# A state-space layer: the skip term moves from a diagonal matmul to an addition on VectorE

**Trace summary.** How to read it: one execution, slowest core, us unless ns; L and a number is a source line. 1 busy time by engine, 2 the same in 40 slices (tenths; PEclk the granted TensorE clock), 3 DMA queues, 4 the chain that set the end, 5 groups by cost and what they waited for, 6 DMA issues and landing times.

```text
span 2324.5 us, 30007 instructions
## 1 busy us (share of the span) xinstructions
PE 2139.9 (92%) x11393; PEld 1118.6 (48%) x11394; DVE 751.1 (32%) x1836; ACT 468.0 (20%) x930; POOL 65.3 (3%) x79
## 2 busy tenths in 40 slices
PE   5999997989999998999989996999889998999998
PEld 4844454343333333333333333844455445787873
DVE  1596233122222222222211223232212353988100
ACT  1011101111111111111110111131112115898100
POOL 0000000000000000000000000000000000222000
PEclk8999997999999999999999997999999999999999
DMA  9645556859999999999996799435133323232241
GB/s 343 223 163 181 208 197 266 352 209 418 418 418 418 418 418 382 418 417 418 418 383 261 318 418 380 142 114 201 62 143 134 124 92 134 73 108 75 100 166 43
DMA packets 158854, 591.29 MB, mean 254 GB/s; under 512 B 5323, under 2 KB 6927, under 8 KB 125887
## 3 DMA queue, kind: packets, MB, share of 16 engines
q1 hardware_dynamic: 152512, 573.08, 63.0%
q0 software_dynamic: 4384, 16.40, 2.0%
q10 hardware_dynamic: 1887, 0.81, 0.1%
HBM read 589.23 MB, written 1.05 MB: 254 GB/s over the span
## 4 chain that ended last, share of the span: by engine, by line
PE 74%; DMA 15%; DVE 4%; ACT 3%; DVEq 2%; issue 2%; ACTq 0%; SPq 0%
PE PS L616 22%; PE PS L912 13%; DMA W<-in_w_gu 13%; PE PS L604 10%; PE PS L935 6%; PE PS L1111 4%; PE PS L631 4%; PE PS L859 2%; PE PS L948 2%; PE PS L1184 1%; DVE BIG L1906 1%; PE PS L691 1%; PE PS L876 1%; DVE BIG L1910 1%; DMA W<-in_w_mod 1%
## 5 line engine op out<-in xcount | busy, mean ns | idle before, releaser
L616 PE MATMUL PS<-W,BIG 128*128 128x512 f32 x1152 | 502.8, 598 | 5.0 <-DVE BIG L2340 2.9
L912 PE MATMUL PS<-W,BIG 128*64 128x512 f32 x2048 | 451.8, 595 | 21.1 <-DMA W<-in_w_gu 20.9
L616 PEld LDWEIGHTS PS<-W,BIG 128*128 128x128 f32 x1152 | 220.4, 192 | 278.0 <-issue 271.4
L912 PEld LDWEIGHTS PS<-W,BIG 128*64 128x64 f32 x2048 | 142.2, 137 | 313.0 <-issue 270.7
L935 PE MATMUL PS<-W,BIG 128*64 128x512 f32 x1024 | 229.2, 601 | 6.9 <-ACT BIG L1390 6.9
L604 PE MATMUL PS<-BIG,W 128*128 128x256 f32 x1024 | 222.2, 380 | 1.4 <-ACT BIG L354 1.4
L604 PEld LDWEIGHTS PS<-BIG,W 128*128 128x128 f32 x1024 | 194.5, 190 | 28.8 <-ACT BIG L354 2.1
L1904 DVE TENSOR_SCALAR BIG<-PS 128x512 f32<-128x512 f32 (+1 forms) x38 | 24.7, 650 | 380.1 <-PE PS L912 356.0
L935 PEld LDWEIGHTS PS<-W,BIG 128*64 128x64 f32 x1024 | 71.2, 138 | 144.3 <-issue 126.5
L1111 PE MATMUL PS<-BIG,W 128*128 128x256 f32 x512 | 118.4, 385 | 0.5 <-ACT BIG L1545 0.5
L1385 ACT ACTIVATE BIG<-BIG 128x512 f32<-128x512 f32 x32 | 20.2, 630 | 489.0 <-DVE BIG L1904 489.0
(11 more groups left out here) (458 smaller groups left out, 1927.7 us busy)
## 6 DMA issues: line engine op xcount, KB each, us to landing
W<-in_w_gu SPq DMA_DIRECT2D x128, 2048.0 KB, 17.6
W<-in_w_dn SPq DMA_DIRECT2D x64, 2048.0 KB, 19.3
W<-in_w_in SPq DMA_DIRECT2D x24, 2048.0 KB, 14.5
W<-in_w_mod SPq DMA_DIRECT2D x12, 2048.0 KB, 9.6
W<-in_gla_w_in SPq DMA_DIRECT2D x10, 2048.0 KB, 7.8
W<-in_s_w_in SPq DMA_DIRECT2D x8, 2048.0 KB, 8.9
W<-in_s_w_glu SPq DMA_DIRECT2D x8, 2048.0 KB, 8.0
W<-in_w_out SPq DMA_DIRECT2D x6, 2048.0 KB, 7.8
```

Of the source, the lines that this page charges most:

```text
L616: ins = pe.matmul(ps[:, t, :], lhs(i * KT + k)[:, t * P:(t + 1) * P], w[:, k, :], start=i + k == 0, stop=last_chunk and k == KT - 1)
L912: ins = pe.matmul(PS[hh[h], g, :], XET[:, k, :], gu_w(k)[:, g * D + h * CH:g * D + (h + 1) * CH], start=False, stop=k == KT - 1, skip_grou ...
```

**Old kernel.**

| what | value |
|---|---|
| time, median of 3 runs | 2331.89 us (2325.42 to 2332.66) |
| the profiled execution: time, span | 2326.36 us, 2324.5 us |
| TensorE (PE) busy | 2139.9 us, 92% |
| VectorE (DVE), ScalarE (ACT), GpSimd (POOL) busy | 751.1, 468.0, 65.3 us |
| mean granted TensorE clock, share of full | 0.974 |
| L1588, the diagonal's construction, mean of one | 402 ns |
| L1702, a scalar_tensor_tensor on 128 x 255 elements in another stage, mean | 464 ns |
| L1631, GELU of the first 12 tiles | from 2138.88 us, 2.76 us long |
| L1184, first products of the gate | from 2141.99 us |

**Computes.**

```python
u, z = jnp.split(h @ w_in, [D_INNER], axis=-1)          # D_INNER = 2048
u32 = u.reshape(bsz, seqlen, S5_GROUPS, S5_GROUP)       # 128 groups of 16 channels
...
_, states = lax.associative_scan(combine, (a, bu), axis=1)
y = (jnp.einsum('blgp,gip->blgi', jnp.real(states), c_re)
     - jnp.einsum('blgp,gip->blgi', jnp.imag(states), c_im))
y = y + d_skip * u32
y = jax.nn.gelu(y.reshape(bsz, seqlen, D_INNER))
y = y * jax.nn.sigmoid(y @ w_glu + b_glu)
y = y * jax.nn.silu(z)
return y @ w_out
```

**Change tried.** The matmul with the diagonal matrix of `d_skip` and the activation that builds the matrix go. `direct` begins the accumulation with its other product. VectorE adds `d_skip * u` to the bank when `from_state` has filled it, at the start of its pass two tiles later, and for the last two tiles behind the loop. ScalarE's `y_out` waits for this addition, through a semaphore that VectorE's scans and additions share, and no longer for `from_state` itself.

```diff
+        def scanned(ct):
+            return ct + 1 if ct < 2 else 2 * ct
+        def skipped(ct):
+            return min(2 * ct + 3, 2 * S5_CT)
...
-                pool.wait_ge(ev("s5_scanned"), ct + 1)
+                pool.wait_ge(ev("s5_step"), scanned(ct))
...
-                pe.matmul(PS[:, 6 + b, 0:T], DSK[b], U16[:, ct, :], start=True, stop=False, skip_group_check=True)
-                pe.matmul(PS[:, 6 + b, 0:S5_N], KB[b], U16[:, ct, 0:S5_N], start=False, stop=False, skip_group_check=True)
+                pe.matmul(PS[:, 6 + b, 0:S5_N], KB[b], U16[:, ct, 0:S5_N], start=True, stop=False, skip_group_check=True)
...
-                act.activation(DSK[ct % 2], ident, ACT.Identity, scale=PC[:, 4, 64 + ct:65 + ct]).then_inc(ev("s5_ctw"), 1)
+                ins.then_inc(ev("s5_ctw"), 1)
...
             def y_out(ct):
-                act.wait_ge(ev("s5_out"), ct + 1)
+                act.wait_ge(ev("s5_step"), skipped(ct))
...
+            def skip(ct):
+                y = PS[:, 6 + ct % 2, 0:T]
+                dve.wait_ge(ev("s5_out"), ct + 1)
+                dve.scalar_tensor_tensor(y, U16[:, ct, :], PC[:, 4, 64 + ct:65 + ct], y, ALU.mult, ALU.add).then_inc(ev("s5_step"), 1)
...
                 if ct >= 2:
-                    dve.wait_ge(ev("s5_out"), ct - 1)
+                    skip(ct - 2)
...
+            for ct in (S5_CT - 2, S5_CT - 1):
+                skip(ct)
```

More of the change, by code:

```diff
@@ L502, in build @@
         CTW = [TAB2[:, 512 * i:512 * i + 512].rearrange("p (a q b i) -> p a q b i", a=4, q=PAIRS, b=2) for i in range(2)]
-        DSK = [BIG[:, B9 + D + P * i:B9 + D + P * i + P] for i in range(2)]
         UX = [BIG[:, B9 + 1280 + T * i:B9 + 1280 + T * i + T].rearrange("p (h n) -> p h n", h=2) for i in range(2)]
@@ L1586, in spread_c @@
                     r = slice(64 * b, 64 * b + 64)
-                    act.activation(CTW[ct % 2][r, :, :, b, :], CT[r, :, ct * PAIRS:(ct + 1) * PAIRS, :], ACT.Copy)
-                act.activation(DSK[ct % 2], ident, ACT.Identity, scale=PC[:, 4, 64 + ct:65 + ct]).then_inc(ev("s5_ctw"), 1)
+                    ins = act.activation(CTW[ct % 2][r, :, :, b, :], CT[r, :, ct * PAIRS:(ct + 1) * PAIRS, :], ACT.Copy)
+                ins.then_inc(ev("s5_ctw"), 1)
             def turned_copy(ct):
@@ L2319, in _ @@
                     ins = dve.tensor_tensor_scan(SA[b][:, q, :], r_, IC[:, q, :], 0.0, ALU.mult, ALU.add)
-                ins.then_inc(ev("s5_scanned"), 1)
+                ins.then_inc(ev("s5_step"), 1)
                 dve.drain()
```

**Outcome.** The edit hardly moved the run time (+0.33%).

| | before | after |
|---|---|---|
| time, median of 20 runs each | 2331.50 us | 2338.99 us (2332.25 to 2341.07) |
| ratio to before, 95% interval | | 1.0033 (1.0024 to 1.0041) |
| profiled execution, span | 2324.5 us | 2331.7 us |
| TensorE busy | 2139.9 us | 2135.4 us |
| VectorE, ScalarE busy | 751.1, 468.0 us | 758.0, 465.3 us |

The kernel became slower by about 0.3%, 7.5 us. TensorE lost 4.5 us of work and the span grew by 7.2 us. The times of either kernel fall in two groups some 6 us apart (before 2325 to 2329 and 2331 to 2339 us, after 2332 to 2335 and 2338 to 2341 us), and both profiled executions, 2326.36 and 2333.56 us, lie in the lower one, so the traces compare like with like.

A forecast was written before the change was run, and what follows sets the result against it. TensorE paced the loop before; a VectorE-ScalarE ring would pace it after. Loop +0.7 us, gate's product +3.8, one direct product -0.5, last addition +0.5: +4.5 us, 2336 us, range 2327 to 2342.

The forecast's parts named there:

- no change beyond 0.3%: Whole kernel: time expected to stay within 0.3% of the kernel before, at +4.5 us; chance 0.68.
- the last passes: End of the state-space loop: tile 13's copy moves 4.5 us later, the gate's product starts some 3.8 us later.
- no gain from the dropped matmuls: State-space loop: the two diagonal matmuls' 0.49 us per pass, 7.8 us in all, turn into TensorE waiting.
- the ring of VectorE and ScalarE: State-space loop: addition releases copy, sines follow it, VectorE's rotation needs the sines; pass becomes 11.43 us.
- the loop's term: State-space loop: each pass about 0.05 us longer, times 14 passes, about +0.7 us.
- The way to a slower kernel that was named: Addition takes 0.7 us, 1.28 us table load follows the wait: 0.25 x 14 + 1.3 more, 2341 us; slower: 0.25.

**Why the prediction was right about the mechanism and short on the loop.**

The prediction was 2336 us, in a range of 2327 to 2342, with no change beyond 0.3% held likeliest; the time was 2339.0 us, and the ratio of 1.0033 lies a hair above that bound, with an interval (1.0024 to 1.0041) on both sides of it. Of the 3 us that the forecast fell short, nearly all lies in the loop.

**Main cause.** ScalarE's output copy stands ahead of the sines in ScalarE's order, and the change made this copy wait for an addition that VectorE makes only at the start of a pass, the pass that needs those sines. With the copy moved behind the sines, and the same addition and the same wait kept, the kernel took 2323.6 us, 0.9969 of the time before, where the changed kernel's ratio was 1.0033: 0.0064 x 2331 = 15 us hang on that order (13.3 us in the traces from the first scan to the end), of which up to 2.6 us are two table loads that this order spares ScalarE in the last passes. Of what the change cost, 7.5 us by the medians and 7.2 us in the traces, the loop over the tiles lost 3.4 us and the last passes 3.9 us; in the last passes the same wait kept ScalarE idle for 4.53 us and held back the large GELU, and with it the gate's product.

**Right: no gain from the dropped matmuls.** The 0.49 us that they held in each pass, 7.8 us in all, were forecast to turn into waiting. TensorE's busy time fell by 4.5 us and the span grew by 7.2. Over 134 us of the loop TensorE was busy without a gap before, and for 128.2 us after. The gain was there to be had: in three kernels where the ring of VectorE and ScalarE was broken TensorE was busy without a gap again, and the pass fell from 11.39 us to 10.94 or 10.95.

**Right: a ring of VectorE and ScalarE, and not VectorE's work.** With an addition of the same size made on a scratch buffer, so that the copy did not wait, the kernel took 2323.4 us (ratio 0.9972). With the wait kept and the addition left out it took 2328.7 us (0.9991). Neither alone makes the kernel slower than before, though the wait alone still delays the gate's product, by 2.9 us against the kernel with the work alone. Together they make the ring:

| step of the ring | predicted | measured after |
|---|---|---|
| start of the addition to start of the copy | 0.51 | 2075.13 - 2074.61 = 0.52 |
| start of the copy to end of the sines | 3.12 | 2078.28 - 2075.13 = 3.15 |
| end of the sines to the rotation | 0.05 | 2078.39 - 2078.28 = 0.11 |
| rotation to the next addition | 7.75 | 2086.15 - 2078.39 = 7.76 |
| pass | 11.43 | 11.54 |

The largest miss in it is the hand-over from ScalarE's sines to VectorE's rotation, forecast at 0.05 us and measured at 0.11.

**Wrong: the loop's term, +0.7 us for fourteen passes; it measured 3.4 us up to the end of the last sines.** The forecast set the ring against TensorE's steady pass and put nothing for the pass in which the ring first closes. VectorE begins the loop behind TensorE. Before, its first scans came at 1993.82, 2004.36, 2014.89 and 2025.69 us, 10.5 to 10.8 us apart, near its own pace, until it had caught up and ran at TensorE's 11.39; meanwhile neither ScalarE nor TensorE waited for it, and their passes were 11.4 us from 1994 us on. After, the first copy that waits for VectorE's addition stood idle for 2.85 us, until 1994.42 us, and the sines behind it began 2.5 us later than before. VectorE's lag thus went over to ScalarE and TensorE at once. The eleven steady passes that follow took 11.53 us against 11.38, 1.6 us in all, where 0.05 us each was forecast: the ring was 0.1 us longer than its sum. In the last pass 0.7 us came back.

**Right: the last passes.** The copy of tile 13 was to move by 4.5 us against VectorE's pass and the gate's product to start 3.8 us later for it; between the last sines and the gate's product it measured 11.43 - 7.52 = 3.9 us. Counted against VectorE's last pass, as the forecast was, the copy moved by 4.1 us and the gate's product by 3.5. With that one copy put behind the GELU, the interval fell to 6.6 us and the kernel took 2331.4 us (ratio 1.0004), while the pass stayed 11.52 us.

**The way to a slower kernel that was named did not come.** It had the addition take 0.7 us and ScalarE's table load follow the wait. The addition took 0.48 us, and the load ran ahead of the wait: it began at 2139.42 and the copy at 2145.24. The Trainium skill, in "ScalarE: Activation LUTs", section "What ACT_TABLE_LOAD costs", gives about 1283 ns for a load and about 1380 ns of a drain with it. The traces agree on the load, 1.28 us, and not on the drain: before, ScalarE's work ahead of a load ended at 2128.33, the load began at 2128.35 and its activation at 2129.64.

What stays open: which engine would pace the loop with the ring broken and the addition kept. TensorE's pass is 10.95 us, and with the ring broken the chain of waits through the loop holds its work alone, with the addition left out and with it kept. But VectorE's own pass is 10.54 us without the addition and 10.94 with it, with 0.16 us of idle time ahead of its rotation that no other engine caused. The two limits lie too close together for these runs to part them.

**What to carry to other kernels.**

When a wait is moved from one engine to another, follow the ring: ask what stands behind the waiting instruction in its engine's order, and whether the engine that is waited for needs it in the same pass. If so, put what the other engine needs ahead of the wait, and the same work may be a gain. Then look at the first pass in which the new wait acts: an engine that starts behind hands its lag to the engine that now waits for it, here 2.85 us at once, which a steady pass does not show. And look at the last passes by themselves, where the work that hid a wait is gone.

**What the runs showed of the hardware.**

The addition costs the same on an accumulator bank as in the other memory: 484 ns on 128 x 256 elements with the bank as one source and as destination, 480 ns on the scratch buffer, and in both the first scan starts 0.40 us after it. An operation of the same kind and size in another stage of these kernels (L1721) reads the bank and writes the other memory, and takes 478 ns. The Trainium skill, in "VectorE: DVE Perf Modes", section "The TRN2 errata — SBUF-src ops pay a fixed extra latency per instruction", gives 120 cycles of fixed cost from the bank to the other memory and 58 within the other memory, at 0.96 GHz an estimated 65 ns more from the bank; these rows, 478 against 480 ns, show no such difference.

TensorE's clock was at its lower level behind the long wait. The view of stretches, after (us, busy us and instructions of PE, PEld, DVE, ACT, POOL, then the granted clock):

```profile
2133.00:2137.00 4.00, 3.23 (x58) 2.71 (x56) 2.28 (x8) 3.91 (x7) 1.50 (x2) 1.00 0.68 223
...
2146.40:2148.40 2.00, 2.00 (x9) 2.00 (x10) 1.91 (x6) 1.97 (x1) 0.58 (x1) 0.50 0.00 0
```

After 9.34 us without a matmul the granted clock was 0.50, the 1.2 GHz level, and eight small products, those of L1158, took 1.97 us; a pass earlier, at 1.00, they took 1.10. In the kernel before, the same eight took 1.97 us at 0.50, behind an idle time of 4.35 us, and in the kernel with the large GELU put ahead of tile 13's copy 1.10 us at 1.00, behind 3.25 us. The gate's first 48 products took 11.78 us after, at a mean granted clock of 0.90, and 13.35 us at 0.79 in the kernel with the copy put behind the sines: there the gate's product began 15.1 us earlier, counted from the first scan, and these 48 ended 13.5 us earlier.
